# Three reorderings in a two-block transformer kernel: rotary key, latent queries, router logits

## The diff under test

The transposes of the rotary key move on PE from before xbc0 part 1 to after the query GEMMs, and DVE's copy of the key to 16 heads moves with them. The first four heads of both tiles are rotated in one go as soon as wq0 is there, the other twelve heads after wq2, by tile; PE waits for the first part before heads 0 to 3, for the rest before head 4. Last, PE transposes the residual itself, not the normalised residual; the factor of each token is applied to the logits, DVE forms the normalised residual of the second tile after the low halves.

```diff
@@ -1313,8 +1313,6 @@
             rotate(pb[:, :, 256:272], pb[:, :, 272:288], cos2, sin2,
                    [ropetmp2[:, k, 0:32].rearrange("p (t d) -> p t d", t=TT) for k in range(4)], "kp_rotated")
             lo_parts("ck", 2, 11, D("g_ckv"))
-            wait_full(dve, ("kp", 0))
-            release(v.tensor_copy(km[64:96, :, :], pj(("kp", 0))[0:32, 0:S].unsqueeze(1).to_broadcast([32, 16, S])), ("kp", 0))
             def conv_taps(i):
                 for j in range(2):
                     job = (f"xbc{i}", j)
@@ -1337,14 +1335,21 @@
                     v.scalar_tensor_tensor(d, d, 1.0, cv[:, j, :, :], ALU.add, ALU.mult).then_inc(sem("silu_done"), 1)
 
             conv_taps(0)
-            for i in range(3):
+            for t in range(TT):
+                wait_done(dve, ("wq0", t))
+            qh = qm[:, :, 0:4 * 96].rearrange("p t (h d) -> p t h d", d=96)
+            rotate(qh[:, :, :, 64:80], qh[:, :, :, 80:96], cos2.unsqueeze(2).to_broadcast([P, TT, 4, 16]), sin2.unsqueeze(2).to_broadcast([P, TT, 4, 16]),
+                   [ropetmp2[:, k, 0:P].rearrange("p (t h d) -> p t h d", t=TT, d=16) for k in range(4)], "qm_rotated")
+            wait_full(dve, ("kp", 0))
+            release(v.tensor_copy(km[64:96, :, :], pj(("kp", 0))[0:32, 0:S].unsqueeze(1).to_broadcast([32, 16, S])), ("kp", 0))
+            for i in (1, 2):
                 for t in range(TT):
                     wait_done(dve, (f"wq{i}", t))
             for t in range(TT):
-                qh = qm[:, t, :].rearrange("p (h d) -> p h d", d=96)
-                rotate(qh[:, :, 64:80], qh[:, :, 80:96], cos2[:, t, :].unsqueeze(1).to_broadcast([P, 16, 16]),
-                       sin2[:, t, :].unsqueeze(1).to_broadcast([P, 16, 16]),
-                       [ropetmp2[:, k, :].rearrange("p (h d) -> p h d", d=16) for k in range(4)], "qm_rotated", t + 1)
+                qh = qm[:, t, 4 * 96:].rearrange("p (h d) -> p h d", d=96)
+                rotate(qh[:, :, 64:80], qh[:, :, 80:96], cos2[:, t, :].unsqueeze(1).to_broadcast([P, 12, 16]),
+                       sin2[:, t, :].unsqueeze(1).to_broadcast([P, 12, 16]),
+                       [ropetmp2[:, k, 0:192].rearrange("p (h d) -> p h d", d=16) for k in range(4)], "qm_rotated", t + 2)
             for t in range(TT):
                 for i in range(2):
                     copy(("vv", 2 * t + i), vm[:, t, 512 * i:512 * i + 512])
@@ -1574,15 +1579,30 @@
             cross_weights(3)
             cross_lo(2)
             cross_lo(3)
-            residual("xo", "m", "mn_ready")
+            def add_cross(t):
+                for i in range(2):
+                    job = (f"xo{i}", t)
+                    wait_full(dve, job)
+                    d = x[:, t, 512 * i:512 * i + 512]
+                    release(v.tensor_tensor(d, pj(job)[:, :], d, ALU.add), job)
+                for i in range(2):
+                    wait_done(dve, (f"xo{i}", t))
+
+            add_cross(0)
+            norm_tile("m", x, xn, "mn_ready", 0)
+            add_cross(1)
             lo_parts("m", 8, 0, D("g_moe"))
+            norm_tile("m", x, xn, "mn_ready", 1)
+            dve.wait_ge(sem("mn_ready"), 2)
 
 
             R3 = lambda k, w, o=0: rtl[:, k, :].rearrange("p (t w) -> p t w", t=TT)[:, :, o:o + w]
             copy(("rt", 0), lgt[:, :], rows=slice(0, 36), cols=slice(0, S))
             wait_full(dve, ("rtt", 0))
-            release(v.tensor_tensor(R3(0, 36), pj(("rtt", 0))[:, 0:P].rearrange("p (t w) -> p t w", t=TT)[:, :, 0:36],
-                                    D("b_rt").unsqueeze(1).to_broadcast([P, TT, 36]), ALU.add), ("rtt", 0))
+            for t in range(TT):
+                k = STAT["m"] + RSTD + t
+                ins = v.scalar_tensor_tensor(R3(0, 36)[:, t, :], pj(("rtt", 0))[:, 64 * t:64 * t + 36], col(k), D("b_rt"), ALU.mult, ALU.add)
+            release(ins, ("rtt", 0))
             wait_done(dve, ("rtt", 0))
 
             def first_of(src, w, mx, out):
@@ -2091,14 +2111,14 @@
             fm("xbc0", 0, xhi, xlo)
             pe.wait_ge(sem("ck_ready"), 2)
             transposes("ck", 2, tiles(pb))
+            fm("xbc0", 1, xhi, xlo)
+            for i in range(3):
+                gemm(f"wq{i}", tm, xhi, xlo, 8, 3, None if i else "qa")
             pe.wait_ge(sem("kp_rotated"), 1)
             begin(("kp", 0))
             for t in range(TT):
                 ins = nc.tensor.transpose(pj(("kp", 0))[0:32, t * P:t * P + P], pb[:, t, 256:288], ident)
             end(ins, ("kp", 0))
-            fm("xbc0", 1, xhi, xlo)
-            for i in range(3):
-                gemm(f"wq{i}", tm, xhi, xlo, 8, 3, None if i else "qa")
             wait_done(pe, ("ck", 0))
 
             n = UNIT["kn"][0]
@@ -2127,9 +2147,9 @@
                     end(ins, job)
             ins.then_inc(weights_used, 1)
 
-            pe.wait_ge(sem("qm_rotated"), 2)
 
             def latent_queries(p):
+                pe.wait_ge(sem("qm_rotated"), 1 if p < 2 else 1 + TT)
                 begin(("mQ", p))
                 for c in range(2):
                     for t in range(TT):
@@ -2307,7 +2327,16 @@
             tm("xo1", 0, xhi, xlo, 8)
             wait_done(pe, ("xO", 3))
             pair_ends("xo0", "xo1", xhi, xlo, 8)
-            transposes("m", 8, tiles(xn), "mn_ready", 2)
+            for t in range(TT):
+                for i in range(2):
+                    wait_done(pe, (f"xo{i}", t))
+                for c in range(8):
+                    job = ("m", c // 2)
+                    if t == 0 and c % 2 == 0:
+                        begin(job)
+                    ins = nc.tensor.transpose(pj(job)[:, c % 2 * S + t * P:c % 2 * S + t * P + P], x[:, t, c * P:c * P + P], ident)
+                    if t == 1 and c % 2:
+                        end(ins, job)
 
             begin(("rt", 0))
             wh, wl = parts(UNIT["rt"][0], 8, 36)
```

## The program it belongs to

```python
def mla_branch(q_a, c_kv, k_rope, positions, q_a_norm, w_q_b, kv_a_norm, w_kv_b):
    b, s, _ = q_a.shape
    q = (rms_norm_2(q_a, q_a_norm) @ w_q_b).reshape(b, s, MLA_HEADS, QK_HEAD_DIM)
    kv = (rms_norm_2(c_kv, kv_a_norm) @ w_kv_b).reshape(b, s, MLA_HEADS, QK_NOPE_DIM + V_HEAD_DIM)
    q_nope, q_pe = q[..., :QK_NOPE_DIM], q[..., QK_NOPE_DIM:]
    k_nope, v = kv[..., :QK_NOPE_DIM], kv[..., QK_NOPE_DIM:]
    q_pe = apply_rope(q_pe, positions)
    k_pe = apply_rope(k_rope[:, :, None, :], positions)
    q = jnp.concatenate([q_nope, q_pe], axis=-1)
    k = jnp.concatenate([k_nope, jnp.broadcast_to(k_pe, (b, s, MLA_HEADS, QK_ROPE_DIM))], axis=-1)
    o = causal_block_attention(q, k, v, QK_HEAD_DIM ** -0.5)
...
def hierarchical_moe(h, w_rg, b_rg, w_re, b_re, w_gate, w_up, w_down):
    b, s, d = h.shape
    t = h.reshape(b * s, d)
    g_logits = (t @ w_rg).astype(jnp.float32) + b_rg
    g_sel = jnp.argmax(g_logits, axis=-1)
    e_logits = ((t @ w_re).astype(jnp.float32) + b_re).reshape(-1, N_EXPERT_GROUPS, EXPERTS_PER_GROUP)
...
    h = h + memory_cross_attention(rms_norm_2(h, norm_xattn[i]), ...)
    h = h + hierarchical_moe(rms_norm_2(h, norm_moe[i]), ...)
```

## Where the time went without the edit

| what | us |
|---|---|
| median of three runs | 1148.51 |
| the profiled execution, its own time | 1146.04 |
| its span | 1144.2 |
| PE busy in the span (91%) | 1037.1 |
| POOL busy (48%) | 550.2 |
| DVE busy (53%) | 611.3 |
| PE busy in 380 to 386 us, granted clock 0.64 | 0.54 of 6.00 |
| PE busy in 416 to 422 us, granted clock 1.00 | 1.52 of 6.00 |
| PE busy in 422 to 428 us, granted clock 0.55 | 3.90 of 6.00 |
| PE busy in 428 to 440 us, granted clock 0.94 | 12.00 of 12.00 |
| PE busy in 880 to 884 us, granted clock 0.93 | 0.70 of 4.00 |

### Its profile

How to read it: one execution, slowest core, us unless ns; L and a number is a source line. 1 busy time by engine, 2 the same in 40 slices (tenths; PEclk the granted TensorE clock), 3 DMA queues, 4 the chain that set the end, 5 groups by cost and what they waited for, 6 DMA issues and landing times.

```text
span 1144.2 us, 19553 instructions
## 1 busy us (share of the span) xinstructions
PE 1037.1 (91%) x7820; PEld 865.3 (76%) x7820; DVE 611.3 (53%) x1338; ACT 424.5 (37%) x632; POOL 550.2 (48%) x411
## 2 busy tenths in 40 slices
PE   6998999988967779999999899999997899998994
PEld 4887988988947769999977689978886555565561
DVE  7848355367635763662328986730123655444444
ACT  5554243422315445654553444444443111211112
POOL 4666633457746776665765448979753000000000
PEclk9999898999987889999999999999999999999997
DMA  7655512333433453333432325545565979999992
GB/s 289 221 188 180 184 38 86 118 112 129 148 110 111 147 184 112 127 132 116 148 140 102 119 78 185 184 148 186 183 227 206 388 278 370 418 420 420 420 420 95
DMA packets 32051, 224.96 MB, mean 197 GB/s; under 512 B 3680, under 2 KB 3808, under 8 KB 5216
## 3 DMA queue, kind: packets, MB, share of 16 engines
q1 hardware_dynamic: 31104, 220.62, 51.4%
q10 hardware_dynamic: 864, 3.15, 0.8%
HBM read 273.04 MB, written 1.05 MB: 240 GB/s over the span
## 4 chain that ended last, share of the span: by engine, by line
POOL 39%; issue 28%; PE 23%; DMA 4%; DVE 3%; ACT 1%; POOLq 0%; SPq 0%; ACTq 0%; DVEq 0%
POOL wlo L541 39%; PE ps L2405 6%; DMA ring<-in_experts 4%; PE ps L2346 4%; PE ps L2417 3%; PE ps L1811 2%; PE ps L1813 2%; PE ps L1812 2%; PE ps L2433 2%; DMA raw<-in_weights 1%; PE ps L2391 0%; ACT whi L567 0%; DVE xcf L1088 0%; PE ps L2426 0%; DVE stat L943 0%
## 5 line engine op out<-in xcount | busy, mean ns | idle before, releaser
L541 POOL TENSOR_TENSOR wlo<-raw,whi 128x512 fp32r<-128x512 f32 x406 | 549.8, 1387 | 321.8 <-ACT whi L567 321.8
L1863 PE MATMUL ps<-xhi,whi 128*128 128x256 f32 x960 | 281.3, 293 | 10.8 <-DVE xlo L1211 4.1
L1864 PE MATMUL ps<-xhi,wlo 128*128 128x256 f32 x960 | 275.6, 287 | 0.0
L1865 PE MATMUL ps<-xlo,whi 128*128 128x256 f32 x960 | 275.1, 287 | 0.0
L567 ACT ACTIVATE whi<-raw 128x2048 fp32r<-128x2048 f32 x112 | 214.0, 1914 | 138.3 <-PE ps L1865 65.7
L1863 PEld LDWEIGHTS ps<-xhi,whi 128*128 128x128 f32 x960 | 188.5, 196 | 14.9 <-issue 8.0
L1864 PEld LDWEIGHTS ps<-xhi,wlo 128*128 128x128 f32 x960 | 188.3, 196 | 1.0 <-issue 0.7
L1865 PEld LDWEIGHTS ps<-xlo,whi 128*128 128x128 f32 x960 | 188.2, 196 | 0.0
L1811 PE MATMUL ps<-whi,xhi 128*128 128x512 f32 (+3 forms) x298 | 117.0, 393 | 5.8 <-POOL wlo L541 3.7
L1812 PE MATMUL ps<-wlo,xhi 128*128 128x512 f32 (+3 forms) x298 | 114.2, 383 | 0.0
L1813 PE MATMUL ps<-whi,xlo 128*128 128x512 f32 (+3 forms) x298 | 114.1, 383 | 0.0
(11 more groups left out here) (462 smaller groups left out, 1488.8 us busy)
## 6 DMA issues: line engine op xcount, KB each, us to landing
ring<-in_experts SPq DMA_DIRECT2D x144, 1024.0 KB
raw<-in_weights SPq DMA_DIRECT2D x112, 1024.0 KB, 4.8
x<-in_x SPq DMA_DIRECT2D x2, 512.0 KB, 4.6
memt<-in_mem ACTq DMA_DIRECT2D x1, 1024.0 KB, 8.5
decay<-in_decay ACTq DMA_DIRECT2D x1, 512.0 KB, 3.8
npost<-in_norm_post ACTq DMA_DIRECT2D x1, 512.0 KB, 5.3
nfin<-in_norm_final ACTq DMA_DIRECT2D x1, 512.0 KB, 8.9
out<-xn SPq DMA_DIRECT2D x2, 256.0 KB, 2.4
```

What stands on the lines that cost most here:

```text
L541: ins = pool.tensor_tensor(wlo[:, j, c], raw[:, j, c], whi[:, j, c].bitcast(f32), ALU.subtract)
L1863: mm(o_, wh[:, k, cc], hi[:, k0 + r0 + k, :], start=first, stop=False, skip_group_check=True)
L1864: mm(o_, wl[:, k, cc], hi[:, k0 + r0 + k, :], start=False, stop=False, skip_group_check=True)
L1865: ins = mm(o_, wh[:, k, cc], lo[:, k0 + r0 + k, :], start=False, stop=last, skip_group_check=True)
```

## A guess before measuring

PE's standing still for DVE's key and query rotations in the latent stage was taken as the main loss. Gains of 10.5 + 1.3, about 12 us, bring 1148.5 to 1137 us, range 1132 to 1143.

## Timing with the edit

Run time went down by 1.2%.

The changed kernel takes 1133.91 us (median of four runs, 1131.96 to 1137.02) against 1146.76 us for the kernel before (four runs, 1143.43 to 1149.18). The ratio is 0.9878 with a 95% interval of 0.9849 to 0.9908, so it is faster by 0.9% to 1.5%. The profiled execution took 1137.02 us, the slowest of the four, with a span of 1135.2 us; its distance to the profiled execution before is only 9.0 us.

The account below looks back on a forecast made before the run.

Parts of the forecast that it names:

- 10.5 us in the latent stage: Latent stage: gain counted out of 11.2 us of PE waits plus what PE loses at granted clocks of 0.64 and 0.55.
- 1.3 us at the router: Router: logit copy and expert stage about 1.5 us earlier, less 0.2 us for one extra small operation.
- PE goes straight on once the key is out of its way, and POOL restarts some 6 us earlier: Latent stage: PE continues with xbc0 part 1, POOL's next unit starts some 6 us earlier, vv ends near 412, not 417.5 us.
- DVE gets a third rotation of about 8.5 us, whatever its width, and ends near 420 us: Latent stage, DVE: three rotations of six operations, 8.5 us each beside POOL; rotations end about 420, value copies and maxima 422.5 us.
- The way to 1150 us: Latent stage: rotations of 9 us or more and the key copy hold DVE until 435 us; 1150 us; chance of slower 0.02.
- PE fills DVE's last microseconds with the heads' transposes and the first interleaved unit: Start of heads: PE works while DVE finishes, so head 0's weights are transposed near 424 us instead of 435.
- The lead is kept to the end: Head loop: it is full on PE, so the 10.5 us gained in the latent stage stay to the end.
- At the router, 3.5 us come off the way and most of it comes back on DVE: Router: second tile's square, root, scaling leave the transposes' way, about 3.5 us; root and scaling, 2.9 us, return behind low halves.

## Looking back

### Why the prediction was right in its total, and where a step missed

The main cause of the measured gain: in the latent stage TensorE no longer stands still for two rotary rotations on VectorE. Before it waited 5.5 us for the rotary key and 5.7 us for the queries; after, both waits are absent, and one of 3.6 us has come. With the wait for the scaled latent ahead of them (0.5 us before, 1.7 us after) these waits add up to 11.7 us before and 5.3 us after, 6.4 us less. From VectorE's first addition of the step bias, ahead of all that was changed, to the transposes behind the 16 heads, the stretch shrank by 6.7 us (180.0 to 173.3 us). With the rotary parts alone the kernel took 1137.3 us against 1146.8 us, 8.5 us of the gain; with the router part alone it took 1143.9 us, and in its trace the stretch from the second residual tile to the first selection matrix shrank from 20.9 to 18.9 us, as it does with the whole change.

The prediction was 1137 us, a gain of 11.5 us; the medians are 12.9 us apart. It was the sum of 10.5 us in the latent stage and 1.3 us at the router. In the traces these terms measured 6.7 and 2.0 us, 8.7 us together. By the traces the first term was too large, and the near hit of the total owes something to luck; the medians alone do not exclude it (8.5 us with the rotary parts alone, within 4 to 13 us). The trace after runs 1.1 us ahead of the trace before already at the start of the stage; this is in every lead below unless it is said to be taken off. Point by point:

- **PE goes straight on once the key is out of its way, and POOL restarts some 6 us earlier.** Right. PE was busy 6.00 of 6.00 us at 380 to 386 us, after 0.54 before, and POOL's long run began at 388.84 us instead of 395.94 us, after idling 0.9 us instead of 8.0 us; that is 7.1 us earlier, 6.0 us with the 1.1 us taken off. The query, key and value GEMMs ended about when forecast, near 411 us (412 was said). With the key's move alone the kernel took 1142.0 us, 4.9 us less.
- **DVE gets a third rotation of about 8.5 us, whatever its width, and ends near 420 us.** Right in kind, too long by nearly 4 us (2.7 us with the 1.1 us taken off). The added rotation, 128 columns wide, cost 7.3 us, one of 192 columns 8.0 us and one of 256 columns 8.5 us while POOL ran, so the width counts a little. But POOL stopped at 415.07 us, and the last three operations took 0.35 us instead of 1.4 us each; DVE reached the value copies at 416.31 us. The way to 1150 us, with DVE busy until 435 us, did not come.
- **PE fills DVE's last microseconds with the heads' transposes and the first interleaved unit, so that the first softmax weights are transposed near 424 us, 11 us earlier.** This step failed. The unit writes into one of four PSUM banks that the values still occupied, and DVE's value copies stand behind all rotations. PE waited 3.6 us for them and then ran the unit at a granted clock of 0.50 for 4 us; the transposes came at 425.87 us, 9.3 us earlier than before, 8.2 us with the 1.1 us taken off. With the four copies placed between the last two rotations, the wait was gone, the clock stayed at 1.00, and the kernel took 1127.1 us, 19.9 us below the kernel before it was run beside. The new wait would have been longer still had POOL not stopped in time to make DVE's last three operations short, by some 3 us as an estimate (three times 1.4 less 0.35 us); that was not foreseen and is luck.
- **The lead is kept to the end, as PE is full in the head loop.** Not quite. In the two traces the lead is 9.3 us at the last transposes of softmax weights (525.7 against 535.0 us) and 7.8 us at the next stage (534.7 against 542.5 us), 6.7 us with the 1.1 us taken off, where 10.5 us had been counted. In between, the unit of 527 us ran at a granted clock of 0.57, where the kernel before had 1.00. From there to the router nothing changed (335.1 against 335.2 us).
- **At the router, 3.5 us come off the way and most of it comes back on DVE; net 1.3 us.** Right in kind; net it was 2.0 us, with the router part alone as well as with the whole change. The copy of the logits came 2.15 us earlier against the square of the second tile (8.05 instead of 10.20 us), where 1.5 us had been counted, and the two scaled additions cost 0.19 us more than the one. The expert stage kept the gain within what traces differ by: from the first selection matrix to the end it is 244.7 to 246.5 us in every trace.

What stays open is a part of the size. The two profiled executions are 9.0 us apart, the medians 12.9 us (by the ratio's interval, 10.5 to 17.3 us). The stretch ahead of the change, in which all kernels do the same, took 356.9 to 362.5 us in seven traces, of seven kernels, so one pair of traces can't settle 4 us. One source of such scatter was seen: the key's wait that the change removes was 5.5, 2.2 and 6.6 us in three traces that all had the same instructions there (the kernel before, the router part alone, the rotation split alone). What it is on average was not measured.

### What to carry to other kernels

Before counting on one engine to fill another's busy time, follow not only the data of the work that would fill it but also the buffer it writes: here the inputs were there and the bank was not. When an engine's list is reordered, put first in it what frees a buffer or feeds the critical engine, and last what is needed last; moving four copies ahead of one rotation took 5.8 us off the heads, from the first query transposes to the transposes behind the 16 heads, nearly as much as the 6.7 us that the two rotary parts had taken off the latent stage, without removing any work. And when short VectorE operations run beside a busy GpSimd, count instructions, not elements.

### What the runs showed of the hardware

A DVE operation with both inputs in SBUF mostly took a little over the time of one POOL piece, almost whatever its size, as long as POOL was running: 1.26 us for 32 columns, 1.38 us for 128, 1.45 us for 192, 1.51 us for 256, where a POOL piece alone takes 1.25 us (5.02 us for four). Single operations slipped through: in the kernel before and in the one after, the second of the key's six took 0.18 us in the middle of a POOL run (380.49 and 380.53 us). With POOL idle the same operations took 0.18, 0.35 and 0.41 us (32, 192, 256 columns). Copies from PSUM were not touched (2.48 us for four, beside POOL or not). The Trainium skill, "SBUF — State Buffer", section "SBUF: two separate sides", says that VectorE with two SBUF inputs and a GpSimd operation that reads SBUF compete for one shared pair of ports, and that whichever starts first holds it for its whole instruction; the rows agree in that 32 columns cost 1.26 us, as long as one POOL piece. What was not expected is how much it makes of chance: the key's six small operations took 6.2 us in the kernel before, beside a POOL run without a pause, and 3.0 us in the kernel after, where a pause of 1.0 us fell among them.

TensorE's granted clock fell to 1.2 GHz at 527 us without any long wait ahead of it: the longest was 0.87 us, among short transposes and products. The windows of the kernel after and, second, of the one before at the same work:

```profile
527.00:531.00 4.00, 4.00 (x23) 4.00 (x23) 1.09 (x5) 0.16 (x1) 3.77 (x4) 0.57 0.02 4
```

```profile
536.60:540.60 4.00, 4.00 (x36) 4.00 (x35) 1.09 (x5) 0.60 (x1) 4.00 (x4) 1.00 0.01 4
```

23 matmuls in 4 us against 36. The instructions ahead of it are the same, and so are the last two waits, 0.27 and 0.87 us. It fell in the three kernels that have both rotary parts; with the key moved alone, the rotation split alone, the router part alone, and in the kernel before, it stayed at 1.00 behind the same two waits, so they alone do not decide it. The Trainium skill, "TensorE: Matmul & The Clock Gate", section "A second HAM failure mode: psum-queue depth-cycling", tells of a kernel whose frequent short idle times between groups of matmuls made the clock fall and rise; the trace agrees that such a fall needs no long idle (0.87 us here), though here the clock fell once. It cost about 1.5 us, the lead lost there; why it falls in one schedule and not in the other was not tested.
